# A decoder trunk: attention's q and k computed features-first instead of transposed

### What is the reference?

```python
def apply_partial_rope(x, cos, sin):          # ROT_DIM = 16 of the 64 features of a head
    half = ROT_DIM // 2
    x1, x2, rest = x[..., :half], x[..., half:ROT_DIM], x[..., ROT_DIM:]
    c, s = cos[None, :, None, :], sin[None, :, None, :]
    return jnp.concatenate([x1 * c - x2 * s, x2 * c + x1 * s, rest], axis=-1).astype(x.dtype)

def dilated_attention_mixer(x, w_in, w_out, cos, sin):
    qkv = (x @ w_in).reshape(B, S, N_GROUPS, 3, ATT_HEADS, ATT_HD)      # 3 groups, 16 heads of 64
    for g, (win, dil) in enumerate(DILATION_PAIRS):
        q = apply_partial_rope(qkv[:, :, g, 0], cos, sin)
        k = apply_partial_rope(qkv[:, :, g, 1], cos, sin)
        v = qkv[:, :, g, 2]
        o, l = dilated_window_attention(q, k, v, win // dil, dil)
...
    alpha = jax.nn.softmax(jnp.stack(lses, axis=0), axis=0)
    o = jnp.sum(alpha[..., None] * jnp.stack(outs, axis=0), axis=0)
    return o.reshape(B, S, ATT_HEADS * ATT_HD).astype(x.dtype) @ w_out
```

### Which lines change?

The matmuls of q and k exchange sides (`features_half`): a unit is now 128 features by all 256 tokens, so the result is already features by tokens, and `transpose_qk` and `copy_qkT` are gone. The rotation partner of a feature now lies 8 partitions away; VectorE fetches it by a shuffle of partitions in groups of 32, and the tables hold 1 and 0 for features that are not rotated. The first quarter takes its three v pieces first; its scores move into the second quarter. Scores of the other quarters move by one or two units. The two gain loads of this sublayer are issued in the second quarter instead of at its start.

```diff
@@ -65,7 +65,7 @@
 T_PROBS = (slice(0, 2 * P), slice(2 * P, 5 * P))
 
 REGION = 9872
-ROPE_AT = REGION - 2 * 2 * QH * ROT
...
@@ -308,8 +306,8 @@
         used[0] = 0
 
         qk = [xn[:, 0, n * 512:(n + 1) * 512].rearrange("p (t c) -> p t c", t=TILES) for n in range(2)]
-        qk.append(from_region([TILES, QH * HD]))
-        rope_c, rope_s = ([from_region([QH, ROT]) for _ in range(TILES)] for _ in range(2))
+        qk.append(from_region([2, SEQ]))
+        partner = [from_region([2, SEQ]) for _ in range(2)]
         qT = from_region([NG, 2, SEQ])
         kT = from_region([NG, 2, SEQ])
...
@@ -696,14 +688,18 @@
                         elif q >= OUT_PIECES - 2:
                             last.then_inc(y_ready, 1)
 
+            def features_half(slot, acc, j):
+
+                for k in range(KD):
+                    cols = slice(k * 256 + j * P, k * 256 + (j + 1) * P)
+                    last = products(acc, w_high[:, slot, cols], w_low[:, slot, cols], xT_high()[:, k, :],
+                                    xT_low()[:, k, :], k == 0, k == KD - 1)
+                return last
...
@@ -765,36 +761,17 @@
                     i, t = att_unit(quarter, n)
                     p = w0 + att_piece(quarter, i)
                     weights_ready(p)
-                    pe.wait_ge(proj_copied, UNITS * quarter + n - 1)
-                    last = tokens_first(p % RING, ps[:, att_bank(quarter, n), 0:256], t)
+                    pe.wait_ge(proj_copied, n - 5 if quarter == 0 and n < 8 else UNITS * quarter + n - 1)
+                    acc = ps[:, att_bank(quarter, n), 0:256]
+                    if 1 <= i <= QK:
+                        last = features_half(p % RING, acc, t)
+                    else:
+                        last = tokens_first(p % RING, acc, t)
                     last.then_inc(proj_ready if t == 0 else piece_used, 1)
 
...
                 def scores(quarter, pair):
 
-                    pe.wait_ge(qkT_done, 2 * QK * (quarter + 1))
+                    pe.wait_ge(rope_done, QK * (quarter + 1))
                     if pair:
                         pe.wait_ge(masked, 4 * quarter + 2)
...
@@ -882,50 +859,50 @@
                             first_three(sub, n // 3, proj_ready, last=0)
                         else:
                             first_three(sub, n // 3, proj_ready, n % 3, n % 3)
...
-                        if n == 15:
+                        if quarter:
+                            at = late(before)
+                            if n == at:
+                                scores(before, 1)
+                            if n == at + 2:
+                                transpose_probs(before, 0, 0, 0)
+                                transpose_probs(before, 0, 1, 1)
+                            if n == at + 3:
+                                transpose_probs(before, 0, 2, 0)
+                            if n == at + 4:
+                                times_v(before, 0, 1)
+                            if at + 5 <= n < at + 8:
+                                transpose_probs(before, 1, n - at - 5, 0)
+                            if n == at + 8:
+                                times_v(before, 1, 0)
+                        if quarter == 1 and n == 2:
+                            scores(0, 0)
+                        if quarter and n == 16:
                             scores(quarter, 0)
-                        if n == 17:
-                            scores(quarter, 1)
 
                 end = QUARTERS - 1
                 project_out_of(0, 0, (0, 1))
                 project_out_of(0, 0, (2, 3))
+                scores(end, 1)
+                project_out_of(0, 1, (0, 1))
+                project_out_of(0, 1, (2, 3))
                 transpose_probs(end, 0, 0, 0)
                 transpose_probs(end, 0, 1, 1)
-                project_out_of(0, 1, (0, 1))
+                project_out_of(0, 2, (4, 5))
                 transpose_probs(end, 0, 2, 0)
-                project_out_of(0, 1, (2, 3))
+                project_out_of(0, 3, (4, 5))
                 times_v(end, 0, 1)
-                project_out_of(0, 2, (4, 5))
-                project_out_of(0, 3, (4, 5))
+                pe.wait_ge(masked, 4 * QUARTERS)
+                project_out_of(1, 0, (0, 1))
                 transpose_probs(end, 1, 0, 0)
                 transpose_probs(end, 1, 1, 1)
                 project_out_of(0, 2, (6,))
                 transpose_probs(end, 1, 2, 0)
                 project_out_of(0, 3, (6,))
                 times_v(end, 1, 1)
+                project_out_of(1, 0, (2, 3)).then_inc(piece_used, 1)
                 for q in (2, 3):
                     project_out_of(0, q, (7,)).then_inc(y_ready, 1)
-                for q in range(OUT_PIECES - 1):
+                for q in range(1, OUT_PIECES - 1):
                     project_out_of(1, q, tuple(range(4 * (q // 2), 4 * (q // 2) + 4))).then_inc(piece_used, 1)
                 project_out_of(1, OUT_PIECES - 1, (4, 5))
                 transpose_next(sub)
...
@@ -1133,8 +1110,20 @@
                         last = nc.scalar.activation(v_rest[row:row + CW, r, :], at[r * CW:(r + 1) * CW, :], ACT.Copy)
                     last.then_inc(proj_copied, 1)
                     return
-                to = qk[(i - 1) % 3][:, t, :] if i else v_first[quarter % 2][:, t, :]
-                nc.scalar.activation(to, at, ACT.Copy).then_inc(proj_copied, 1)
+                if i == 0:
+                    nc.scalar.activation(v_first[quarter % 2][:, t, :], at, ACT.Copy).then_inc(proj_copied, 1)
+                    return
+                no = qk_no(quarter, i)
+                if no >= 3:
+
+                    act.wait_ge(rope_done, no - 2)
+                nc.scalar.activation(qk[no % 3][:, t, :], at, ACT.Copy).then_inc(proj_copied, 1)
+
+            def load_gains(joint):
+
+                act.dma_start(gain[:, 0, :], gains[2 * joint + 1].partition_broadcast(P)).then_inc(gain_landed, 16)
+                if joint + 1 < SUBLAYERS:
+                    act.dma_start(gain[:, 1, :], gains[2 * joint + 2].partition_broadcast(P)).then_inc(gain_landed, 16)
...
@@ -1169,17 +1158,12 @@
                         square_x(joint, 1)
                     else:
                         square_x(joint, 1)
-                        if KINDS[joint] == "att":
-                            att_copy_out(joint, 0, 0)
-                            att_copy_out(joint, 0, 1)
                         high(w0 + 3)
                 if before_ffn(joint):
                     silu_of(joint, 0)
                 xT(joint, 1)
-
-                act.dma_start(gain[:, 0, :], gains[2 * joint + 1].partition_broadcast(P)).then_inc(gain_landed, 16)
-                if joint + 1 < SUBLAYERS:
-                    act.dma_start(gain[:, 1, :], gains[2 * joint + 2].partition_broadcast(P)).then_inc(gain_landed, 16)
+                if KINDS[joint] != "att":
+                    load_gains(joint)
...
@@ -1295,33 +1272,31 @@
                 for quarter in range(QUARTERS):
                     before = quarter - 1
                     for n in range(UNITS):
-                        if quarter or n >= 2:
-                            att_copy_out(sub, quarter, n)
...
+                        att_copy_out(sub, quarter, n)
+                        if quarter:
+                            at = late(before)
+                            if n == at + 1:
+                                exp(before, 1, 1)
+                                exp(before, 1, 0)
+                            if n == at + 2:
+                                copy_pT(before, 0, 0, 0)
+                                copy_pT(before, 0, 1, 1)
+                            if n == at + 3:
+                                copy_pT(before, 0, 2, 0)
+                            if n == at + 4:
+                                o_high(before, 0, 1)
+                            if at + 5 <= n < at + 8:
+                                copy_pT(before, 1, n - at - 5, 0)
+                            if n == at + 8:
+                                o_high(before, 1, 0)
                         if n % 2:
                             high(w0 + QP * quarter + n // 2 + 5)
-                        if n == 15:
+                        if quarter == 1 and n == 1:
+                            load_gains(sub)
+                        if quarter == 1 and n == 2:
+                            exp(0, 0, 1)
+                            exp(0, 0, 0)
+                        if quarter and n == 16:
                             exp(quarter, 0, 1)
                             exp(quarter, 0, 0)
 
...
@@ -1502,24 +1477,25 @@
                 nc.vector.tensor_tensor(oT_lo[:, h_slot(i), :], h[:, i % 2, :], oT_hi[:, h_slot(i), :],
                                         ALU.subtract).then_inc(hT_split, 1)
 
-            def rotate(sub, quarter, r):
-
-                m, before = att_part(quarter, r), 2 * QK * quarter + r
```

(153 more changed lines are left out.)

3 lines of the change are left out of this document (removed).

### What does the profiler show before the change?

How to read it: one execution, slowest core, us unless ns; L and a number is a source line. 1 busy time by engine, 2 the same in 40 slices (tenths; PEclk the granted TensorE clock), 3 DMA queues, 4 the chain that set the end, 5 groups by cost and what they waited for, 6 DMA issues and landing times.

```text
span 2057.2 us, 36522 instructions
## 1 busy us (share of the span) xinstructions
PE 2032.5 (99%) x15148; PEld 1895.8 (92%) x15148; DVE 1172.6 (57%) x1399; ACT 977.4 (48%) x1212; POOL 26.5 (1%) x52
## 2 busy tenths in 40 slices
PE   7999999999999999999999999999999999999998
PEld 6999989998999999988998999998999899998998
DVE  5455756456545655556555645656545655676453
ACT  5444444445344666665434434644434443544442
POOL 0000000000000000000000000000000000000000
PEclk9999999999999999999999999999999999999999
DMA  8544646545554644436554654544554655555551
GB/s 311 205 184 164 223 166 234 196 184 199 191 192 156 207 162 146 163 124 212 196 186 176 226 201 180 198 164 158 198 203 177 225 184 184 189 201 195 205 184 62
DMA packets 56128, 386.23 MB, mean 188 GB/s; under 512 B 6608, under 2 KB 7120, under 8 KB 10960
## 3 DMA queue, kind: packets, MB, share of 16 engines
q1 hardware_dynamic: 52416, 372.20, 49.6%
q10 hardware_dynamic: 3600, 12.39, 1.8%
HBM read 383.51 MB, written 1.05 MB: 187 GB/s over the span
## 4 chain that ended last, share of the span: by engine, by line
PE 96%; DMA 1%; ACT 1%; issue 1%; DVE 1%; POOL 0%; DVEq 0%; POOLq 0%; SPq 0%; ACTq 0%
PE ps L501 29%; PE ps L503 29%; PE ps L502 29%; PE ps L514 2%; PE ps L520 2%; PE ps L517 2%; PE ps L536 1%; DMA raw<-stream 1%; PE ps L791 0%; ACT w_high L1072 0%; PE ps L838 0%; PE ps L596 0%; PE ps L814 0%; DVE w_low L1443 0%; PE ps L849 0%
## 5 line engine op out<-in xcount | busy, mean ns | idle before, releaser
L1443 DVE TENSOR_TENSOR w_low<-raw,w_high 128x2048 fp32r<-128x2048 f32 x352 | 804.4, 2290 | 321.7 <-ACT w_high L1072 321.7
L501 PE MATMUL ps<-xT_both,w_high 128*128 128x256 f32 x2656 | 737.1, 278 | 0.0
L502 PE MATMUL ps<-xT_both,w_high 128*128 128x256 f32 x2656 | 735.6, 277 | 0.0
L503 PE MATMUL ps<-xT_both,w_low 128*128 128x256 f32 x2656 | 735.3, 277 | 0.0
L1072 ACT ACTIVATE w_high<-raw 128x2048 fp32r<-128x2048 f32 x352 | 670.8, 1911 | 59.9 <-DMA raw<-stream 43.7
L502 PEld LDWEIGHTS ps<-xT_both,w_high 128*128 128x128 f32 x2656 | 500.4, 188 | 0.0
L501 PEld LDWEIGHTS ps<-xT_both,w_high 128*128 128x128 f32 x2656 | 498.8, 188 | 0.1
L503 PEld LDWEIGHTS ps<-xT_both,w_low 128*128 128x128 f32 x2656 | 498.6, 188 | 0.0
L1106 ACT ACTIVATE region<-ps 128x256 f32<-128x256 f32 x176 | 67.6, 384 | 666.7 <-PE ps L503 645.4
L501 PE MATMUL ps<-w_high,oT_hi 128*128 128x512 f32 (+1 forms) x896 | 337.4, 377 | 1.5 <-DVE oT_lo L1702 1.5
L503 PE MATMUL ps<-w_high,oT_lo 128*128 128x512 f32 (+1 forms) x896 | 335.5, 374 | 0.0
(11 more groups left out here) (154 smaller groups left out, 1119.8 us busy)
## 6 DMA issues: line engine op xcount, KB each, us to landing
raw<-stream SPq DMA_DIRECT2D x352, 1024.0 KB, 4.8
gain<-gains ACTq DMA_DIRECT2D x23, 512.0 KB, 4.9
x<-x_in SPq DMA_DIRECT2D x2, 512.0 KB, 6.1
gain<-gains SPq DMA_DIRECT2D x1, 512.0 KB, 5.3
out<-x SPq DMA_DIRECT2D x1, 512.0 KB, 2.7
att_mask<-att_mask_in SPq DMA_DIRECT2D x1, 320.0 KB, 4.8
out<-x SPq DMA_DIRECT2D x1, 256.0 KB, 2.1
out<-x ACTq DMA_DIRECT2D x1, 256.0 KB, 2.1
```

The costliest lines, as they stand in the source:

```text
L501: nc.tensor.matmul(acc, lh, rh, start=start, stop=False)
L502: nc.tensor.matmul(acc, lh, rl, start=False, stop=False)
L503: return nc.tensor.matmul(acc, ll, rh, start=False, stop=stop)
L1443: nc.vector.tensor_tensor(w_low[:, p % RING, :], raw[:, p % RAW, :], w_high[:, p % RING, :], ALU.subtract).then_inc(piece_split, 1)
```

### What were the times without the change?

| what | value |
|---|---|
| time, median of 3 runs | 2057.58 us (2056.9 to 2058.85) |
| the profiled execution: its time, its span | 2059.03 us, 2057.2 us |
| TensorE busy, VectorE busy, ScalarE busy, of the span | 99%, 57%, 48% |
| share of TensorE in the chain that ended last | 96% |
| 680 to 690 us: TensorE busy, granted clock | 9.03 of 10 us, 0.83 |
| 760 to 780 us: TensorE, VectorE, ScalarE busy, granted clock | 20.00, 12.19, 13.97 of 20 us, 1.00 |
| features-first matmuls (line 501, 256 columns), mean | 277 to 278 ns, 2656 of them |
| tokens-first matmuls between 670 and 915 us (line 501, 256 columns), mean | 290 ns, 544 of them |
| q/k transposes (line 791), mean | 272 ns, 96 of them, from 671 to 893 us |

### Did it help?

Run time stayed within half a per cent, down by 0.3%.

The kernel after takes 2050.92 us (median of 7 runs, 2048.95 to 2052.45) against 2057.05 us before (7 runs, 2055.17 to 2058.85). The ratio is 0.997, with a 95% interval of 0.9959 to 0.9982. It is faster, by 6.1 us; 13.5 us had been forecast, and 2050.9 us lies just outside the range.

The account below looks back on a forecast made before the run. TensorE was taken to set the pace, busy all the time from 690 to 900 us. From 2057.6 us, 11 us for transposes and 2.5 us for the early wait came off: 2044 us, 2039 to 2050 in 8 of 10 cases.

Parts of the forecast that it names:

- A pair of transposes costs 0.23 us, 48 of them 11 us: Attention sublayer, TensorE: removing 48 steps of two q/k transposes each, about 0.23 us a pair, saves 11 us.
- The projections cost the same with the sides exchanged: Attention projections on TensorE: same number of matmuls, sides exchanged, at the feed-forward's 277 ns a matmul; no added time.
- The early wait of 3.17 us and the low clock behind it shrink: Early attention, TensorE: a wait traced to ScalarE's late copies, plus 1.4 us of lower clock; 2.5 of 4.6 us saved.
- VectorE's four longer passes stay hidden: Attention, VectorE: four passes per q or k piece, 2.4 us against 1.6 us before, should not delay TensorE.
- The strongest way to the other side: Attention: dear shuffle, VectorE behind, each quarter's scores wait 3 us plus 1.4 us lower clock; 18 us, 2064 us; slower 0.04.

### Why the prediction came out too low

The main cause: the change saved what it was meant to save on transposes, 11 us, and gave 5.0 us of it back in the attention sublayer, because the matmuls of its projections then follow one another more slowly. With only the transposes left out of the kernel before, they start 0.1144 us apart on average; in the kernel after, 0.1171 us. Over 1728 matmuls that is 4.7 us.

Most of it comes from the exchange of stationary and moving side. Taking only the transposes out of the kernel before gave 2044.8 us against 2055.8 us. Exchanging the sides of 42 of the 48 q and k units on top of that gave 2049.1 us; the exchanged matmuls, 0.1139 us apart until then, stood 0.1178 us apart, and attention's length on TensorE rose from 263.4 to 267.1 us. So the exchange costs 3.7 us in that order of work. In the new order it costs 2.8 us: putting the sides back there shortened attention from 268.4 to 265.5 us. The rest of the 5.0 us, 1.3 to 2.2 us, belongs to the rest of the change: in the new order, the matmuls with the sides put back were still 0.1154 us apart.

Point by point:

- *A pair of transposes costs 0.23 us, 48 of them 11 us, all on the engine that sets the end.* Right: with the transposes alone left out the kernel was 11.0 us faster, and attention 11.65 us shorter.
- *The projections cost the same with the sides exchanged, since the feed-forward uses that form at the same 277 ns.* Wrong, and this is the step that failed most: it put at nothing what cost 2.8 to 3.7 us. 277 ns is how long one matmul is in the pipeline, averaged over all stages, and it hardly moves with the rate (276 to 277 ns in a feed-forward, 281 ns in the convolution). What costs is the distance of starts. In the trace of the kernel before, the same form had 0.1138 us in the feed-forward and 0.1173 us in the convolution sublayers: the warning was there. The comparison drew on the feed-forward alone.
- *The early wait of 3.17 us and the low clock behind it shrink, for 2.5 us.* This is the second step that failed: only 0.2 us came of it. The mechanism was right, and at the start the gain was larger: the wait fell to 0.84 us, and no low clock followed (granted clock 1.00 from 680 to 690 us, 0.83 before), 3.9 us together. But the prediction looked only at the start. Further on, the new order made TensorE wait 1.60 and 1.72 us for ScalarE's copies of the probabilities, because ScalarE is held up in exponentials that it cannot start yet. The idle time of the sublayer rose from 4.64 to 5.96 us, partly through these two and partly through a wait of 1.80 us at its end (1.47 us before, for another cause); with the 1.54 us of low clock that went, 0.2 us of the 2.5 us was left. Placing the softmax four units later took the two waits away and put 1.8 us of others in their place; attention became 1.15 us shorter.
- *VectorE's four longer passes stay hidden.* Right, though a rotation takes 2.8 us and not 2.4 us: no wait of TensorE ended in one.
- *The strongest way to the other side, a dear shuffle and late scores,* did not come about: the shuffle took 738 to 747 ns, and TensorE never waited for a rotation. Its price was also added up wrongly: 2044 us and 18 us are 2062 us, not 2064 us.

The lengths add up: 275.03 us less 11.65 us for the transposes, plus 3.74 us for the exchanged sides, plus 1.26 us for everything else (order, rotation, gain loads and waits, and the sides of the six units that the exchange above left out), is 268.38 us. With the sides taken last the shares are 2.84 us and 2.16 us. Each length is from one profiled execution. That the exchange slows the step does not hang on one of them: at the same address of x, the exchanged matmuls had 0.1170 to 0.1178 us in four profiles, and kernels with all tokens-first had 0.1144 to 0.1154 us in three.

What stays open is why a run of matmuls takes one step or the other. The traces show a pattern that no experiment has tested: exchanged (features-first) runs that begin behind another kind of operation, a wait or a stretch at a lower clock are nearly always slow (22 of 22 in the old order and 23 of 24 in the new, as are all 13 such runs outside attention), while tokens-first runs that begin so are mostly fast (22 of 30 and 19 of 30 in the same two orders). In attention transposes, scores and products with v break the projections up; in the feed-forward most runs follow other matmuls without a break, and those are fast. This would explain why the feed-forward misled. Putting spare transposes between the units of the kernel after did not speed the exchanged matmuls up (0.1170 us). The address of x has a part too: with x moved by 32 elements only 14 of the 24 exchanged runs that begin so were slow, the mean step of the exchanged matmuls was 0.1157 us, and attention 1.9 us shorter.

### What carries over to other kernels?

On an engine that is always busy, price an instruction by the distance of starts, in a place like the one where it will stand, and not by its mean duration: pipelined durations look alike at different rates. Before exchanging stationary and moving sides, look for that form in every stage of the trace, not only the one where it is fast, and at what stands ahead of each run. And when work is moved to fill one wait, follow the in-order engine that feeds it to the end of the stage: here ScalarE's early place for an exponential held back a copy that TensorE needed.

### What did the runs show of the hardware that was not expected?

Matmuls of 256 columns have two steps in these traces at full granted clock, 0.1133 and 0.118 us, and keep one through a whole run: 0.1137 to 0.1138 us on average in the feed-forwards before attention and 0.1173 us in the convolution, the same in all eight profiles. The Trainium skill ("TensorE: Matmul & The Clock Gate", Back-to-back issue gap) lists 262 cycles for 256 columns as the gap of matmuls without the weight loads' share, an estimated 0.109 us at 2.4 GHz; both measured steps are above it, and the measurement decides.

A lower clock does not follow every wait: the 3.17 us wait before the change was followed by 14 matmuls 0.21 us apart, near twice the usual step, as at the lower of the clock's two levels (1.2 of 2.4 GHz):

```profile
681.32 0.42 PE L502 MATMUL ps<-w_low,xT_both 128*128 128x256 f32 x1
681.54 0.42 PE L503 MATMUL ps<-w_high,xT_both 128*128 128x256 f32 x1
```

The new waits of 1.60 and 1.72 us were followed by no such matmuls (granted clock 1.00 in the 10 us around each). In the sublayer of another mixer (mLSTM), which the change does not touch, the clock was 0.91 for 20 us in the profile after and 1.00 in that before, and the sublayer took about 2 us longer in that one execution:

```profile
1320.00:1340.00 20.00, 19.55 (x144) 18.92 (x145) 11.56 (x34) 10.24 (x11) 0.00 (x0) 0.91 0.43 148
```

This is a row by windows (stretch, its length, busy us of PE, PEld, DVE, ACT and POOL, granted clock, DMA share, GB/s). Before attention the profile after was already 1.8 us ahead, a lead that came mostly in the first stage of the program, and the two cancel in the span. It is one reason to read such small effects by stage and not from the whole span.
